# A mixture-of-experts encoder kernel: the experts' outputs go back to their tokens by float32 products in the next position instead of through a DRAM scratch

### Which function is being tuned?

```python
def moe_swiglu(h, router_w, w_gate, w_up, w_down):
    logits = (h @ router_w).astype(f32)
    top_val, top_idx = lax.top_k(logits, TOP_K)          # TOP_K = 2
    top_w = jax.nn.softmax(top_val, axis=-1)
    gates = jnp.sum(jax.nn.one_hot(top_idx, N_EXPERTS, dtype=f32) * top_w[..., None], axis=-2)
    y = jnp.zeros_like(h)
    for e in range(N_EXPERTS):
        y = y + gates[..., e:e + 1].astype(h.dtype) * swiglu(h, w_gate[e], w_up[e], w_down[e])
    return y
...
x = x + y          # then a final RMSNorm
```

### Which lines change?

Every position's output now takes the way that only position 7's took. At q = 20 of each position PE turns that position's part of `pick` (`turn_slots`) and ACT copies it to `put` (`put_slots`). In the next position ACT copies the output to `oe` without a weight (`output_copied`), PE puts it on the tokens after piece q = 6 by four float32 products into banks 6, 7, 4, 5 (`spread_out`; 128 rows deep for a big position's output, two halves of 64 rows for a small one's), and DVE adds them, times the token's weight, to `x_sb` at q = 7, 8, 9 and 10 (`add_output`). PE's first turn of hidden rows (q = 17) and its turn of `pick` (q = 20) wait for these adds, and its products of the down weights wait for `put`.

Gone are the scratch, its filling with zeros, the seven scatters, the four loads back and their adds, the rows' numbers (three small operations of POOL, two or three of DVE in each `slot_info`, three of the fourteen sorting steps), and the waits for scatters. `gather_info` gathers one column instead of three.

```diff
-SORT_AT, SORT_STEPS = 4, 14
+SORT_AT, SORT_STEPS = 4, 11
-SPREAD_BANKS = (0, 1, 2, 3)
+SPREAD_BANKS, SPREAD_LAST = (6, 7, 4, 5), (0, 1, 2, 3)
+SPREAD_AT, ADD_AT = 6, (7, 8, 9, 10)
-BACK = {10: 0, 18: 1, 26: 2, 34: 3}
...
@@ POOL @@
-                    for r in range(2):
-                        pool.dma_start(scratch[r * ROWS:(r + 1) * ROWS, :], zeros).then_inc(scratch_cleared, 16)
-            def scatter_pass(r):
-                for e in range(LAST):
-                    pool.wait_ge(rstd_e_made, told(r, GATHER_OF[e]))
-                    pool.wait_ge(oe_made, outs(r, e + 1))
...
-                        pool.indirect_dma_start(scratch, bass.IndirectOffsetOnAxis(ap=row_e[:, e % 4:e % 4 + 1], axis=0), oe[:], None,
-                                                bounds_check=2 * ROWS - 1, oob_is_err=False).then_inc(scattered, 16)
-                pool.wait_ge(scattered, 16 * LAST * r + 16 * LAST)
-                for m in range(4):
-                    if m > 0:
-                        pool.wait_ge(back_added, 4 * r + m)
-                    pool.dma_start(back[:], rows[4 * r + m, :, :]).then_inc(back_landed, 16)
@@ ACT @@
-            def output_scaled(r, e):
+            def output_copied(r, e):
...
-                    act.wait_ge(scattered, 16 * LAST * r + 16 * e)
+                    act.wait_ge(spread, spreads(r, e))
                 for b in range(1 if e in SMALL else 2):
-                    nc.scalar.activation(oe[:, 512 * b:512 * (b + 1)], bank(6 + b), ACT.Copy,
-                                         scale=info_e[:, e % 4, 1:2]).then_inc(oe_made, 1)
+                    nc.scalar.activation(oe[:, 512 * b:512 * (b + 1)], bank(6 + b), ACT.Copy).then_inc(oe_made, 1)
+            def put_slots(r, e):
+                act.wait_ge(pick_turned, POSITIONS * r + e + 1)
+                nc.scalar.activation(put[:], psum[:, 7, 0:TT * P], ACT.Copy).then_inc(put_ready, 1)
@@ DVE @@
-            def add_back(r, m):
-                dve.wait_ge(back_landed, 64 * r + 16 * (m + 1))
-                xs = x_sb[:, m % 2, :]
-                dve.tensor_tensor(xs, back[:], xs, ALU.add).then_inc(back_added, 1)
+            def add_output(r, e, n):
+                t, half = n // 2, n % 2
+                dve.wait_ge(spread, spreads(r, e) + n + 1)
+                xs = x_sb[:, t, 512 * half:512 * (half + 1)]
+                banks, done = (SPREAD_LAST, x_added) if e == LAST else (SPREAD_BANKS, added)
+                dve.scalar_tensor_tensor(out=xs, in0=bank(banks[n]), scalar=weight_of(e, t), in1=xs,
+                                         op0=ALU.mult, op1=ALU.add).then_inc(done, 1)
...
+                    if e > 0 and q in ADD_AT:
+                        add_output(r, e - 1, ADD_AT.index(q))
@@ PE @@
+            def turn_slots(r, e):
+                for t in range(TT):
+                    ins = turn(psum[:, 7, t * P:(t + 1) * P], slots_of(e, t))
+                ins.then_inc(pick_turned, 1)
+            def spread_out(r, e):
+                pe.wait_ge(put_ready, POSITIONS * r + e + 1)
+                pe.wait_ge(oe_made, outs(r, e + 1))
+                for n in range(2 * TT):
+                    t, half = n // 2, n % 2
+                    dst = bank((SPREAD_LAST if e == LAST else SPREAD_BANKS)[n])
+                    if e in SMALL:
                         rows = slice(SLOTS_S * half, SLOTS_S * (half + 1))
+                        ins = mm(dst, put[rows, t * P:(t + 1) * P], oe[rows, 0:512], True, True)
+                    else:
+                        ins = mm(dst, put[:, t * P:(t + 1) * P], oe[:, 512 * half:512 * (half + 1)], True, True)
+                    ins.then_inc(spread, 1)
...
+                    if e > 0 and q == SPREAD_AT:
+                        if e in INFO_IN:
+                            pe.wait_ge(rstd_e_made, told(r, INFO_IN[e]))
+                        spread_out(r, e - 1)
+                    if q == PICK_TURN:
+                        if e > 0:
+                            pe.wait_ge(added, adds(r, e))
+                        turn_slots(r, e)
                     if q in TURNED:
...
+                        if c == 0 and e > 0:
+                            pe.wait_ge(added, adds(r, e))
```

More of the change, by code:

```diff
@@ L99 @@
 CHUNKS_BEFORE = [NC * BIG_BEFORE[s] + NS * SMALL_BEFORE[s] for s in range(POSITIONS + 1)]
-OUTS_BEFORE = [2 * BIG_BEFORE[s] + SMALL_BEFORE[s] for s in range(POSITIONS)]
+OUTS_BEFORE = [2 * BIG_BEFORE[s] + SMALL_BEFORE[s] for s in range(POSITIONS + 1)]
 GATE_S = {7: 0, 23: 1, 37: 2}
@@ L232, in trunk @@
 def trunk(nc, x, ln_mix, w_in, w_out, rel_bias_table, sinks, ln_ffn, ffn_w_gate, ffn_w_up, ffn_w_down,
-          router_w, exp_w_gate, exp_w_up, exp_w_down, ln_final, consts, buckets, zeros, out):
+          router_w, exp_w_gate, exp_w_up, exp_w_down, ln_final, consts, buckets, out):
     with ExitStack() as ctx:
@@ L416, in outs, with spreads, adds, weight_of @@
         def outs(r, s):
-            return OUTS_BEFORE[LAST] * r + OUTS_BEFORE[s]
+            return OUTS_BEFORE[POSITIONS] * r + OUTS_BEFORE[s]
+        def spreads(r, s):
+            return 2 * TT * (POSITIONS * r + s)
+        def adds(r, s):
+            return 2 * TT * (LAST * r + s)
+        def weight_of(s, t):
+            a = RANKED[s]
+            return (weight if a < FIXED else weight_s)[:, t, a:a + 1]
+        def slots_of(s, t):
+            return pick[:, t, SLOT_OF[s] * P:(SLOT_OF[s] + 1) * P].bitcast(F32)
         def copied(r, g):
@@ L779, in _ @@
[L779 to L783, removed]
             pool.wait_ge(route_ready, 1)
@@ L1070, in act_small @@
                                              psum[:, 4 + c % 2, 0:n * P].rearrange("p (k h t) -> p k h t", k=n, h=2), ACT.Copy).then_inc(e_hi, 1)
-                    if s == LAST and q == PICK_TURN:
-                        act.wait_ge(pick_turned, r + 1)
-                        nc.scalar.activation(put[:], psum[:, 7, 0:TT * P], ACT.Copy).then_inc(put_ready, 1)
+                    if q == PICK_TURN:
+                        put_slots(r, s)
                     if s in GATHER_IN and q in (57, 59):
@@ L1505, in vec_expert @@
                         part = hid_e[:, c % 2, 0:E_CHUNKS[c][1]]
-                        dve.scalar_tensor_tensor(out=part, in0=up_chunk(c), scalar=info_e[:, e % 4, 0:1], in1=part,
+                        dve.scalar_tensor_tensor(out=part, in0=up_chunk(c), scalar=info_e[:, e % 4:e % 4 + 1], in1=part,
                                                  op0=ALU.mult, op1=ALU.mult).then_inc(e_hid, 1)
@@ L1540, in vec_small @@
                         part = hid_e[:, c % 2, 0:S_CHUNKS[c][1] // 2]
-                        dve.scalar_tensor_tensor(out=part, in0=small_up(c), scalar=info_e[:, s % 4, 0:1], in1=part,
+                        dve.scalar_tensor_tensor(out=part, in0=small_up(c), scalar=info_e[:, s % 4:s % 4 + 1], in1=part,
                                                  op0=ALU.mult, op1=ALU.mult).then_inc(e_hid, 1)
@@ L1972, in tensor_small @@
                         gather_info(r, INFO_IN[s])
-                    if s == LAST and q == PICK_TURN:
-                        pe.wait_ge(oe_made, outs(r, LAST))
-                        for t in range(TT):
-                            ins = turn(psum[:, 7, t * P:(t + 1) * P], pick[:, t, 0:P].bitcast(F32))
-                        ins.then_inc(pick_turned, 1)
+                    if q == SPREAD_AT:
+                        if s in INFO_IN:
+                            pe.wait_ge(rstd_e_made, told(r, INFO_IN[s]))
+                        spread_out(r, s - 1)
+                    if q == PICK_TURN:
+                        pe.wait_ge(added, adds(r, s))
+                        turn_slots(r, s)
                     if s in GATHER_IN and q == 56:
@@ L1984, in tensor_small @@
                         pe.wait_ge(e_hid, chunks(r, s) + (c + 1))
-                        if c in (0, 1) and s in INFO_IN:
-                            pe.wait_ge(rstd_e_made, told(r, INFO_IN[s]))
+                        if c == 0:
+                            pe.wait_ge(added, adds(r, s))
                         if c >= 2:
@@ L2019 @@
     arrays["const_buckets"] = bucket_rows()
-    arrays["const_zeros"] = np.zeros((ROWS, D_MODEL), np.float32)
     args = [nc.dram_tensor(name, a.shape, mybir.dt.from_np(a.dtype), kind="ExternalInput").ap() for name, a in arrays.items()]
```

139 lines of the change are left out of this document (35 added, 104 removed).

### What does the profiler show before the change?

How to read it: one execution, slowest core, us unless ns; L and a number is a source line. 1 busy time by engine, 2 the same in 40 slices (tenths; PEclk the granted TensorE clock), 3 DMA queues, 4 the chain that set the end, 5 groups by cost and what they waited for, 6 DMA issues and landing times.

```text
span 1102.1 us, 15644 instructions
## 1 busy us (share of the span) xinstructions
PE 1069.8 (97%) x5449; PEld 808.8 (73%) x5449; DVE 705.7 (64%) x863; ACT 610.3 (55%) x784; POOL 31.4 (3%) x41
## 2 busy tenths in 40 slices
PE   8999999999999989999989999999999999999995
PEld 6887888888788768884447888886448888888341
DVE  5777555554677689971038989994009999997111
ACT  6645544443563378760038878883018888875102
POOL 0200000000001000000000000000000000000000
PEclk9999999999999999989999999999999999999999
DMA  9974559555454349989999999999999999999994
GB/s 337 365 237 153 191 189 331 176 185 194 147 187 159 133 140 366 351 310 354 412 410 408 409 410 410 407 401 385 405 414 410 403 414 410 402 416 393 387 414 174
DMA packets 115375, 352.72 MB, mean 320 GB/s; under 512 B 7380, under 2 KB 36276, under 8 KB 107040
## 3 DMA queue, kind: packets, MB, share of 16 engines
q1 hardware_dynamic: 112752, 341.16, 81.4%
q0 software_dynamic: 2144, 9.92, 2.5%
q10 hardware_dynamic: 400, 0.63, 0.2%
HBM read 348.36 MB, written 8.78 MB: 324 GB/s over the span
## 4 chain that ended last, share of the span: by engine, by line
PE 79%; DMA 13%; DVE 3%; SPq 2%; issue 1%; ACT 1%; ACTq 0%; DVEq 0%; POOLq 0%
PE psum L1585 76%; DMA raw<-in_exp_w_down 6%; DMA raw<-in_exp_w_gate 3%; PE psum L1582 3%; DMA back<-scratch 2%; SPq L682 2%; DMA bucket_sb<-const_buckets 1%; DMA scratch<-oe,row_e 1%; DVE w_lo L574 1%; DVE prob L1248 1%; ACT w_hi L590 0%; DVE x_sb L1413 0%; DVE w_lo L597 0%; DVE x_sb L1151 0%; DVE psums L1240 0%
## 5 line engine op out<-in xcount | busy, mean ns | idle before, releaser
L597 DVE TENSOR_TENSOR w_lo<-raw,w_hi 128x1024 fp32r<-128x1024 f32 x330 | 393.4, 1222 | 68.5 <-ACT w_hi L590 35.7
L590 ACT ACTIVATE w_hi<-raw 128x1024 fp32r<-128x1024 f32 x330 | 342.3, 1060 | 100.1 <-PE psum L1585 61.2
L1585 PE MATMUL psum<-w_hi,aT_hi 128*128 128x512 f32 (+1 forms) x900 | 336.9, 380 | 8.7 <-DVE aT_lo L1138 3.3
L1585 PE MATMUL psum<-w_hi,aT_lo 128*128 128x512 f32 (+1 forms) x900 | 332.1, 374 | 0.0
L1585 PE MATMUL psum<-w_lo,aT_hi 128*128 128x512 f32 (+1 forms) x900 | 242.6, 375 | 2.1 <-DVE w_lo L597 1.6
L1585 PEld LDWEIGHTS psum<-w_hi,aT_hi 128*128 128x128 f32 x900 | 170.5, 189 | 41.1 <-issue 4.7
L1585 PEld LDWEIGHTS psum<-w_hi,aT_lo 128*128 128x128 f32 x900 | 170.6, 190 | 28.9
L1585 PEld LDWEIGHTS psum<-w_lo,aT_hi 128*128 128x128 f32 x900 | 161.8, 189 | 35.6 <-DVE w_lo L597 5.2
L574 DVE TENSOR_TENSOR w_lo<-raw,w_hi 128x1024 fp32r<-128x1024 f32 x118 | 145.3, 1239 | 44.6 <-PE psum L1585 44.1
L565 ACT ACTIVATE w_hi<-raw 128x1024 fp32r<-128x1024 f32 x118 | 124.1, 1059 | 88.9 <-PE psum L1585 85.2
L1585 PE MATMUL psum<-raw,aS 128*64 128x512 f32 (+3 forms) x624 | 118.9, 534 | 0.0
(11 more groups left out here) (231 smaller groups left out, 726.9 us busy)
## 6 DMA issues: line engine op xcount, KB each, us to landing
raw<-in_exp_w_down SPq DMA_DIRECT2D x88, 1024.0 KB, 16.9
raw<-in_exp_w_gate SPq DMA_DIRECT2D x64, 1024.0 KB, 16.1
raw<-in_exp_w_up SPq DMA_DIRECT2D x64, 1024.0 KB, 15.4
raw<-in_exp_w_gate SPq DMA_DIRECT2D x24, 768.0 KB, 11.2
raw<-in_exp_w_up SPq DMA_DIRECT2D x24, 768.0 KB, 11.0
raw<-in_w_in SPq DMA_DIRECT2D x17, 1024.0 KB, 6.2
raw<-in_ffn_w_gate SPq DMA_DIRECT2D x22, 512.0 KB, 3.9
raw<-in_ffn_w_up SPq DMA_DIRECT2D x22, 512.0 KB, 5.0
```

The lines of the kernel that those rows point to most:

```text
L590: nc.scalar.activation(w_hi[:, q % HIGHS, :], raw_piece(slot, q % 2), ACT.Copy).then_inc(hi_made, 1)
L597: eng.tensor_tensor(w_lo[:, q % LOWS, :], raw_piece(e_slot[s][q // 2], q % 2), w_hi[:, q % HIGHS, :].bitcast(F32), ALU.subtract).then_inc( ...
L1585: return pe.matmul(dst, a, b, start=start, stop=stop, skip_group_check=True)
```

### How fast was the old version?

| | |
|---|---|
| median of 3 runs | 1098.6 us (1096.19 to 1100.35) |
| the profiled execution | 1103.96 us, its span on the core 1102.1 us |
| busy share of the span | PE 97%, PEld 73%, DVE 64%, ACT 55%, POOL 3% |
| moved by DMA | 352.72 MB, mean 320 GB/s over the span |
| of it by POOL's queue (q0) | 9.92 MB |
| chain that ended last | PE 79%, DMA 13%, DVE 3%, SP's queue 2% |
| mean granted PE clock | 0.989 of full speed |

### What was expected?

From 505 to 1085 us PE and the DMA engines were taken as both full, holding each other through the ring of weight units. PE gets back 18.0 us and pays 24.5: +6.5 on 1098.6 gives 1105, range 1091 to 1113.

### Faster or slower?

Run time went up by 0.61%.

The changed kernel takes 1105.8 us (median of 6 runs, 1103.96 to 1108.55), the kernel before beside it 1098.9 us (6 runs, 1096.19 to 1100.58). The ratio is 1.0061, with a 95% interval from 1.0047 to 1.0076: 6.9 us slower. The forecast was 1105, by +6.5 us.

A forecast was written before the change was run, and what follows sets the result against it.

The forecast's parts named there:

- PE's price: Positions 0 to 6: output products and turns of `pick` add 24.5 us on PE, at least 16.5, at most some 28.
- The 256-column row: Profile row of float32 products 128 rows deep, 16 records in 3.62 us; scaled to 3.6 us per big output.
- the 64-row spread: Position 7's row, eight records in 1.99 us: taken for small outputs, and as lower end for big ones.
- rival 2: About even: PE pays 16.5 to 20 us and gets back 18; 1097 to 1101, say 1098; chance 0.19.
- What PE gets back: PE from 500 us on: 12.2 us waits, 2.2 emptied pipeline, 3.6 clock, at most 18.0 us in all.
- the emptied pipeline: Each of PE's 14 waits costs some 0.16 us beyond its idle time, 2.2 us in all.
- The clock: After two of PE's waits the granted clock falls to 0.91 over 20 us; 3.6 us to get back.
- The profiled time: The profiled execution's 5.4 us above the median carries over, so the changed kernel's profile takes about 1110.5 us.
- The transfers: POOL's queue from 505 to 1085 us: 3.98 MB go, 9.9 us of the DMA engines, counting only where transfers are late.
- rival 1: Transfers bind and PE's additions hide in its waits: 9.9 us faster, 1088.7; chance 0.14.
- Position 7 about 12 us later: Sign in the changed kernel's profile: position 7 begins about 12 us later than 1019.85.
- A gap of over 4 us in the transfers before positions 4 and 7: Sign that transfers wait for PE at the changes to these small positions: a gap of more than 4 us.

The follow-up runs named there:

- e1: Changed kernel with each of the 28 float32 products of positions 1 to 7 issued twice; 1125.57 us, ratio to before 1.024.
- e4: Kernel before with the way through the scratch left out and nothing in its place, outputs of positions 0 to 6 missing; 1089.73 us, ratio 0.9912.
- e3: Changed kernel with two rounded products, high and low part, in place of each float32 one; 1098.4 us, ratio to before 0.9987.
- e2: Changed kernel with one rounded product (fp32r) for each float32 one, low part of outputs left out; 1091.18 us, ratio to before 0.9932.

### Why the forecast held

- **PE's price.** Forecast 24.5 us: 3.6 for a big spread, 1.99 for a small one, 0.36 for a turn. Measured 3.63 or 3.45, 2.14, and 0.37 or 0.24, in all 24.0. The 256-column row was the right one to scale from; the 64-row spread, the lower end, on which rival 2 stood, would have been off by some 8 us (five times 3.5 or 3.6 instead of 2.0). That 3.6 fits so well in the small positions is luck: the row's 3.62 us take in the whole length of its last record, and from start to start its records are 0.216 us apart and not 0.226, while the 0.2 us at the ends were not counted. The most that PE could pay adds up to 24.5 + 2.2 + 2.2 = 28.9, not 28; nothing hung on it. e1's second set of products, 44.7 - 24.0 = 20.7 us, cost 19.8 in time. By the Trainium skill, FP8 and Floating Point Precision, section TensorE Precision Notes, a true float32 product takes four passes; the runs come near: 0.86 us against 0.23 for the rounded product of the same columns, 3.7 times.
- **What PE gets back.** Forecast 18.0 us. The 24.0 us less the 0.2 of position 0's turn, which lies ahead of position 1, and less the 6.2 us that the changed kernel is later from there on, leave 17.6. That the total agrees so well is partly luck: the two parts are off by about 1 us with opposite signs. To position 7 the delay was to be 12.0 us, 11.6 without position 0's turn, and is 10.7. In position 7 5.5 us were to come back, and 4.4 did. Of the 17.6 us the rows name some 14: PE's waits fell from 12.4 us (mean of three) to 0.8 and 1.4, and the clock took 3.6 us in each profile before, 1.8 and nothing in the two of the changed kernel. The rest stands where the prediction had 2.2 us for the emptied pipeline, and no row gives it by itself.
- **The clock.** Its 3.6 us came out, but not their cause. In the first profile before the clock fell behind two waits, at 560 and 1030 us. In the other two the waits near 555 us are there without such a fall (1.00 from 560 to 580), and it fell from 1000 to 1030 us (0.94) with no wait of PE ahead of it for over 100 us; the changed kernel's first profile has the same fall there. So only the fall behind the wait for `hid_e`, 1.8 us, is in all three profiles before and in neither after.
- **The profiled time.** It was to be about 1110.5 us and was 1105.55: the 5.4 us of the first profile were not the kernel's.
- **The transfers.** Forecast: worth 9.9 us if they bound alone. e4 shows -9.7. The rule of the Trainium skill, Perfetto Trace Analysis, section Identifying the Most-Contended Engine, leads to this half of the change, and e4 agrees with it. In the changed kernel the relief was paid for on PE, an engine that was itself within 12 us of full.
- **Where rival 1 went wrong.** It was to hold as long as PE's additions stay under 16.5 us. e3 adds 14.5 us and gains next to nothing. The transfers' gain and PE's waits are the same time seen from two ends of the ring. Of the 18.0 us that PE can get back, additions of 16.5 leave 1.5; for the whole 9.9 us PE may, by the forecast's own figures, add no more than 18.0 - 9.9 = 8.1 (the 4 to 7 above by the runs). e2, with 8.9, gains 7.5 by its ratio.
- **Signs.** Eight records of 3.4 to 4 us: yes. Position 7 about 12 us later: 10.7 counted from position 1, though only 6.8 after the 1019.85 us named (1026.63), since position 1 began 5.3 us earlier in this profile. Waits under 3 us: yes, 0.8 and 1.4. Small down products without a wait to the end: yes, no idle time stands between 1026 and 1092 us. A gap of over 4 us in the transfers before positions 4 and 7: only in part. At 7 it is 4.2 us in sum in the first profile (0.86 over the 30 us from 1000 on, 0.14 x 30) and 3.0 in the second (0.90), not as one gap. At 4 there is none: the share from 740 to 800 is 1.00 and only the rate is lower, 383 instead of 395 GB/s. Transfers that stay full at the later changes were named as a sign of being wrong; at position 4 they did, and the time still came out.

### What carries over to other kernels?

Where two resources are both full through a ring, don't add up what a change saves on one: ask how much the other may take before it pays in full. Here the saved transfers left PE some 4 to 7 us of room, the float32 products needed 24, and what lay above the room came out as time at 0.96 for each. Before float32 products are used to move 0/1-selected rows, price the rounded ones. In a small position the high part alone takes 1.12 us instead of 3.63, high and low part together 2.06, at the cost of one subtraction on another engine. e3 keeps both parts and takes back the whole loss; e2 is 0.7% faster than the kernel before, but leaves the low parts out.

### What was not expected of the hardware?

The time up to position 1 differs by 5.5 us between executions of one kernel (497.19 to 502.70 us), with PE busy throughout from 440 to 500 us and no wait of PE in it, as the granted clock goes from 1.00 to 0.94. In the changed kernel the clock was 0.94 from 1000 to 1030 us in one profile and 1.00 in the other, with no wait of PE in the stretch in the first either. What sets it off there was not found.
